# Combining the samples' attention branches as rows in four strips of a bank

**Profiler page.** The page is one execution under the profiler, slowest core; times in us unless marked ns, Lnnn a source line. Parts: engine busy times, 40 slices in busy tenths (PEclk is TensorE's granted clock), DMA queues, the critical chain, the costliest instruction groups (busy, mean ns, idle before and its releaser), DMA issues.

```text
span 1883.3 us, 29037 instructions
## 1 busy us (share of the span) xinstructions
PE 1778.7 (94%) x10616; PEld 1449.7 (77%) x10616; DVE 1330.4 (71%) x1812; ACT 925.6 (49%) x1271; POOL 78.6 (4%) x107
## 2 busy tenths in 40 slices
PE   8999988999999799999988888999999999999998
PEld 5775667999877578877655676888888888888774
DVE  4764877877465567768542365898888888888866
ACT  3333211000033246766455234777777878787553
POOL 0100010000100100000000001000000000000020
PEclk9999979999999789989889787999999999999999
DMA  5546455775661343333869355999999999999890
GB/s 199 197 156 164 105 126 183 262 265 157 190 224 45 140 135 110 115 108 117 287 235 362 124 190 186 359 389 383 371 366 385 390 365 367 378 397 367 302 317 25
DMA packets 191917, 449.47 MB, mean 239 GB/s; under 512 B 12115, under 2 KB 77903, under 8 KB 190426
## 3 DMA queue, kind: packets, MB, share of 16 engines
q1 hardware_dynamic: 183042, 405.31, 60.7%
q0 software_dynamic: 8768, 42.76, 7.1%
HBM read 433.40 MB, written 29.38 MB: 246 GB/s over the span
## 4 chain that ended last, share of the span: by engine, by line
PE 75%; DVE 5%; issue 3%; ACT 2%; DMA 1%; SPq 1%; DVEq 0%; ACTq 0%
PE bank L2810 67%; PE bank L2813 7%; ACT arena L3393 1%; SPq L2664 1%; DMA arena<-in_cache_nsa 1%; DVE arena L1791 1%; DMA ring<-in_cache_nsa 0%; DMA ring<-in_w_moe_gu 0%; ACT ring L3393 0%; DVE ring L2331 0%; DVE uT L3086 0%; DVE rtmp L3082 0%; DVE uT L1791 0%; DVE arena L945 0%; DVE arena L1729 0%
## 5 line engine op out<-in xcount | busy, mean ns | idle before, releaser
L2810 PE MATMUL bank<-arena_r 128*128 128x448 f32 (+3 forms) x3450 | 836.2, 350 | 11.4 <-DVE uT_r L3364 4.6
L2810 PEld LDWEIGHTS bank<-arena_r 128*128 128x128 f32 (+1 forms) x3450 | 619.7, 187 | 79.4 <-issue 18.5
L3393 ACT ACTIVATE arena_r<-ring 128x1792 fp32r<-128x1792 f32 (+3 forms) x232 | 370.4, 1613 | 200.8 <-PE bank L2810 190.6
L2130 DVE TENSOR_TENSOR ring_r<-ring,arena_r 128x1792 fp32r<-128x1792 f32 (+1 forms) x198 | 400.0, 2050 | 58.3 <-ACT arena_r L3393 57.1
L3393 ACT ACTIVATE arena<-bank 64x256 f32<-64x256 f32 (+11 forms) x416 | 176.0, 432 | 309.6 <-PE bank L2810 165.9
L2810 PE MATMUL bank<-arena 128*128 128x256 f32 (+16 forms) x1486 | 254.0, 365 | 7.4 <-ACT arena L3393 4.0
L2810 PE MATMUL bank<-ring_r,arena_r 128*128 128x448 f32 (+1 forms) x770 | 225.9, 374 | 0.0
L2810 PEld LDWEIGHTS bank<-arena 128*128 128x128 f32 (+9 forms) x1486 | 163.9, 165 | 68.5 <-issue 42.7
L2810 PE MATMUL bank<-arena_r,ring_r 128*128 128x264 f32 (+1 forms) x704 | 202.0, 287 | 0.0
L2130 DVE TENSOR_TENSOR arena_r<-arena,arena_r 128x1792 fp32r<-128x1792 f32 (+1 forms) x66 | 126.9, 1936 | 55.6 <-ACT arena_r L3393 54.2
L2810 PEld LDWEIGHTS bank<-ring_r,arena_r 128*128 128x128 f32 x770 | 144.7, 188 | 19.9
(11 more groups left out here) (468 smaller groups left out, 1714.2 us busy)
## 6 DMA issues: line engine op xcount, KB each, us to landing
ring<-in_w_moe_gu SPq DMA_DIRECT2D x132, 896.0 KB, 6.7
ring<-in_w_moe_d SPq DMA_DIRECT2D x55, 1024.0 KB, 6.9
ring<-in_cache_nsa SPq DMA_DIRECT2D x176, 256.0 KB, 4.4
arena<-in_w_moe_gu SPq DMA_DIRECT2D x44, 896.0 KB, 6.7
ring<-in_w_ffn_gu SPq DMA_DIRECT2D x22, 1024.0 KB, 7.7
arena<-in_cache_nsa SPq DMA_DIRECT2D x80, 256.0 KB, 5.9
ring<-in_w_in_a SPq DMA_DIRECT2D x8, 1536.0 KB, 8.4
ring<-in_w_ffn_d SPq DMA_DIRECT2D x8, 1408.0 KB, 7.7
```

The lines of the kernel that those rows point to most:

```text
L2130: V.tensor_tensor(unit_low(c), unit_slot(c), unit_high(c), ALU.subtract).then_inc(S("m_sp"), 1)
L2810: return nc.tensor.matmul(out, lhsT, rhs, start=first, stop=last, **kw_)
L3393: return nc.scalar.activation(out, in_, fn, **kw_)
```

**Old kernel.**

| | before |
|---|---|
| median of 3 runs | 1881.78 us (1879.88 to 1882.52) |
| profiled execution | 1883.3 us span |
| TensorE busy | 1778.7 us, 94% |
| VectorE busy | 1330.4 us, 71% |
| ScalarE busy | 925.6 us, 49% |
| chain that ended last | PE 75%, DVE 5%, issue 3%, ACT 2%, DMA 1% |

**Reference program.**

```python
p_c = masked_softmax(s_c, ...); o_c = einsum('tgrn,ngd->tgrd', p_c, v_cmp)     # compressed: 127 blocks
p_s = masked_softmax(s_s, ...); o_s = einsum('tgrm,tgmd->tgrd', p_s, v_sel)    # selected: 2048 past rows and the new one
p_w = masked_softmax(s_w, ...); o_w = einsum('tgrw,wgd->tgrd', p_w, w_rows[:, 1])   # window: 512 rows and the new one
out = einsum('btcn,btcnd->btnd', gates, stack([o_c, o_s, o_w]))                # 12 heads x 64, for each sample
xs = xs + concatenate([out, mem_attention], -1) @ w_out
```

**Change tried.** The combination yields rows: for each half of four samples one bank is the sum, with a sample in each strip of 32 rows (12 of them heads) and 256 columns. Into that bank go the compressed products, the products with the new rows, and the products of the factors with the partial sums. The bank is copied to SBUF and turned by two transposes, and four copies write the columns of `mixT`. The first half is samples 0 to 3 instead of 0 to 5, and its combination stands after the scores of sample 6. The turn of the compressed weights moves ahead of sample 4's values. Tiles of factors hold 12 heads where they held 32 columns, the last sample's partial sums are copied by ScalarE, and the load that waited for the compressed products is issued ahead of two other loads.

```diff
-        EARLY = 6
+        EARLY = TS // 2
...
+        osum = (rtmp[:, 0:256], rstd[:, 0:256])
...
+        o_sum = (bank[5][:, 0:256], bank[4][:, 0:256])
...
-            def compressed_values():
-
-                pe.wait_ge(*done("pct_ev"))
-                for b in range(TS):
-                    for j in range(2):
-                        m = mm(bank[3][:, NQ * b + 6 * j:NQ * b + 6 * j + 6], vcmp[0:NCMP, b, P * j:P * j + P],
-                               pcT[0:NCMP, b, 6 * j:6 * j + 6])
-                m.then_inc(S("oc_mm"), 1)
+            def compressed_values(half):
+
+                for s in range(4):
+                    b = 4 * half + s
+                    m = mm(o_sum[half][32 * s:32 * s + 32, :], pcT[0:NCMP, b, :], vcmp[0:NCMP, b, :], True, False)
+                return m
...
-            def combine(j, rows, new, samples, factors):
-
-                o, b0, n = bank[4][:, 6 * TS * j:6 * TS * j + 6 * TS], samples[0], len(samples)
+            def add_new(half, rows, new):
+
                 for br in range(2):
-                    mm(o[:, 6 * b0:6 * b0 + 6 * n], rows[:, 3 + 2 * br, P * j:P * j + P],
-                       new[:, br, b0:b0 + n, 6 * j:6 * j + 6], j + b0 + br == 0, False)
-                for b in samples:
-                    for br in range(2):
-                        a = 256 * br + P * j
-                        m = mm(o[:, 6 * b:6 * b + 6], o4[b][:, a:a + P], factors[:, br, b, 6 * j:6 * j + 6],
-                               False, j == 1 and br == 1 and b == TS - 1)
+                    mm(o_sum[half], new[:, br, :], rows[:, 3 + 2 * br, :], False, False)
+
+            def add_past(half, factors):
+
+                for br in range(2):
+                    for s in range(4):
+                        m = mm(o_sum[half][32 * s:32 * s + NQ, :], factors[:, br, s, :],
+                               o4[4 * half + s][:, 256 * br:256 * br + 256], False, br == 1)
+                return m
+
+            def turn_sum(half):
+
+                for j in range(2):
+                    a = (2 * P - 6) * j + P * half
+                    m = tr(bank[0][:, a:a + P], osum[half][:, P * j:P * j + P], P)
                 return m
...
                 turn_weights_s(b)
+                if b == EARLY:
+                    compressed_turn()
...
+                    if b == EARLY + 1:
+                        pe.wait_ge(*done("pct_ev"))
+                    if b == EARLY + 2:
+                        pe.wait_ge(*done("cm_s0"))
                     scores_s(b + 1)
-                if b == EARLY:
+                if b == EARLY + 1:
                     pe.wait_ge(*done("cm_g0"))
-                    pe.wait_ge(S("o_s"), EARLY)
-                    for j in range(2):
-                        combine(j, kvS[0:EARLY], fnew_0, range(EARLY), fmat_0)
-                    compressed_turn()
+                    compressed_values(0)
+                    add_new(0, kvS[0:EARLY], fnew_0)
+                    add_past(0, fmat_0).then_inc(S("cm_a0"), 1)
+                if b == EARLY + 2:
+                    compressed_values(1).then_inc(S("oc_mm"), 1)
...
             vals(TS - 1)
-            compressed_values()
             pe.wait_ge(*done("cm_f"))
...
             m.then_inc(S("cm_b"), 1)
+            add_new(1, kvS, fnew)
+            turn_sum(0)
             pe.wait_ge(*done("cm_g"))
-            pe.wait_ge(*done("oc_ev"))
-            pe.wait_ge(S("o_s"), TS)
-            for j in range(2):
-                m = combine(j, kvS, fnew, range(EARLY, TS), fmat)
-            m.then_inc(S("cm_o"), 1)
-
+            pe.wait_ge(*done("o_last"))
+            add_past(1, fmat).then_inc(S("cm_a"), 1)
+            pe.wait_ge(*done("cm_s"))
+            turn_sum(1).then_inc(S("cm_x"), 1)
...
+            def sample_columns():
+
+                src = bank[0][:, :].rearrange("p (j b h) -> p j h b", j=2, b=TS)
+                dst = mixT[:, :, TP:NT].rearrange("p (j i) b -> p j i b", j=2)
+                for n, (to, frm, i0, i1, c0, c1) in enumerate(((0, 0, 0, 2, 0, 3), (64, 64, 1, 3, 3, 6), (0, 64, 2, 3, 4, 5), (64, 0, 0, 1, 1, 2))):
+                    link(V.tensor_copy(dst[to:to + 64, :, i0:i1, :], src[frm:frm + 64, :, c0:c1:2, :]), "mixT" if n == 3 else None)
...
+            sp.wait_ge(*done("oc_mm"))
+            load(first_late)
             sp.wait_ge(S("pv_mm"), TS - 1)
             load(first_late + 1)
             load(first_late + 2)
-            sp.wait_ge(*done("oc_mm"))
-            load(first_late)
```

More of the change, by code:

```diff
@@ L49 @@
     "once_mm": (("mkT_mm0", 1), ("ms_pt0", 1), ("ms_o0", 1), ("ms_ot0", 1), ("gb_mm", 1), ("hn_mm", 1), ("hn_bc", 8), ("mkT_mm1", 1), ("qr_mm", 1), ("ms_o1", 1), ("ms_ot1", 1),
-                ("pc_s0", 1), ("pc_t", 1), ("pc_o", 1), ("im", 2), ("cm_t0", 1), ("cm_b0", 1), ("pct", 1), ("cm_t", 1), ("oc_mm", 1), ("cm_b", 1), ("cm_o", 1),
+                ("pc_s0", 1), ("pc_t", 1), ("pc_o", 1), ("im", 2), ("cm_t0", 1), ("pct", 1), ("cm_b0", 1), ("cm_a0", 1), ("oc_mm", 1), ("cm_t", 1), ("cm_b", 1), ("cm_a", 1), ("cm_x", 1),
                 ("rt", 1), ("cum", 1), ("m_row0", 1), ("ux_t", 1), ("xt", 2), ("xw_mm", 1), ("f_mm", 6)),
@@ L57 @@
         "bg_ev", "ub_l", "ms_q1", "q12", "ms_d1", "qr_ev", "ms_p1", "ms_pte1", "ms_oc1", "mixm1", "pc_d0", "pc_w", "pc_oe", "pz0", "pc_d", "pc_p", "imp", "sel", "pc_d1", "pc_p1", "imp1", "sel1",
-        "cm_d0", "cm_f0", "cm_g0", "pct_ev", "cm_d", "cm_f", "oc_ev", "cm_g", "mixT", "wo_l", "u4", "rank", "rt_d", "m_oh", "y_at",
+        "cm_d0", "pct_ev", "cm_f0", "cm_g0", "cm_s0", "cm_d", "cm_f", "cm_g", "cm_s", "mixT", "wo_l", "u4", "rank", "rt_d", "m_oh", "y_at",
         "m_ex", "f_w", "xh0", "xte0", "xh1", "xte1", "f_acc0", "f_acc1", "f_acc2", "f_ye1", "f_s0", "f_s1", "f_s2", "f_rc0", "f_y0", "f_rc1", "f_y1", "f_rc2", "f_y2")),
@@ L68 @@
     "once_act": (("ua_h", 1), ("ms_e0", 1), ("o_si", 2), ("uh", 8), ("ub_h", 1), ("gates", 3), ("ms_e1", 1), ("pc_e0", 1), ("pc_te", 1), ("pc_e", 2),
-                 ("cm_e0", 1), ("cm_e", 1), ("wo_h", 1), ("rt_e", 1), ("m_blk0", 1), ("ux_e", 1), ("xsi0", 1), ("xhc0", 1), ("xsi1", 1), ("xhc1", 1), ("f_wt", 1), ("xye", 1), ("xw", 1), ("f_ye0", 1), ("f_ss0", 1), ("f_ss1", 1), ("f_rs0", 1), ("f_ss2", 1), ("f_rs1", 1), ("f_rs2", 1)),
+                 ("cm_e0", 1), ("cm_e", 1), ("o_last", 1), ("wo_h", 1), ("rt_e", 1), ("m_blk0", 1), ("ux_e", 1), ("xsi0", 1), ("xhc0", 1), ("xsi1", 1), ("xhc1", 1), ("f_wt", 1), ("xye", 1), ("xw", 1), ("f_ye0", 1), ("f_ss0", 1), ("f_ss1", 1), ("f_rs0", 1), ("f_ss2", 1), ("f_rs1", 1), ("f_rs2", 1)),
 }
@@ L535, in build @@
         sel4 = area(P, TS, 8)
-        oc = area(P, TS, 2, 6)
         slc0 = place()
@@ L583, in build @@
         pc = area(NQ, TS, NSEG, base=flat_ring)
-        pcT = area(P, TS, NQ, base=flat_ring)
         imp = area(NKV, TS, 33, base=flat_ring)
@@ L589, in build @@
         assert place() <= 2 * SLOT
+        pcT = flat_ring[:, place() - TS // 2 * NSEG:place() - TS // 2 * NSEG + TS * 32].rearrange("p (b h) -> p b h", b=TS)
         scp = flat_ring[:, SLOT + SLOT // 2:SLOT + SLOT // 2 + 768].rearrange("p (i h n) -> p i h n", i=2, h=NQ)
@@ L624, in build @@
         sqf = sq.rearrange("p k n -> p (k n)")
-        oTsb = sqf[:, 1536:1632].rearrange("p (b j c) -> p b j c", b=TS, j=2)
         o4 = [sqf[:, 512 * i:512 * i + 512] for i in range(3)]
@@ L633, in build, with strips @@
         g8 = small[0:TS, 344:380]
[L635 to L639, removed]
-        EARLY = 6
[L642 to L647, removed]
+        EARLY = TS // 2
+        def strips(v):
+            return v.rearrange("p r (s h) -> p r s h", s=4)
+        ex8 = s4[0:TS, 0, 0:320].rearrange("p (r c h) -> p r c h", r=2, c=5)
+        el8 = s4[0:TS, 0, 320:416].rearrange("p (r c h) -> p r c h", r=2, c=4)
+        fnew = s4[0:TS, 1, 0:256].rearrange("p (r m) -> p r m", r=2)
+        fmat = s4[:, 1, 256:352].rearrange("p (r b h) -> p r b h", r=2, b=4)
+        m8, l8s, f8 = (s4[0:TS, 1, a:a + 24].rearrange("p (r h) -> p r h", r=2) for a in (384, 448, 512))
+        osum = (rtmp[:, 0:256], rstd[:, 0:256])
+        ex8_0 = mkvf[0:EARLY, 128:448].rearrange("p (r c h) -> p r c h", r=2, c=5)
+        el8_0 = rstd[0:EARLY, 0:96].rearrange("p (r c h) -> p r c h", r=2, c=4)
+        m8_0, l8s_0, f8_0 = (sqf[0:EARLY, a:a + 24].rearrange("p (r h) -> p r h", r=2) for a in (1536, 1560, 1584))
+        fmat_0 = sqf[:, 1632:1728].rearrange("p (r b h) -> p r b h", r=2, b=4)
+        fnew_0 = sqf[0:EARLY, 1728:1984].rearrange("p (r m) -> p r m", r=2)
+        o_sum = (bank[5][:, 0:256], bank[4][:, 0:256])
         def past_rows(b, c):
@@ L1329, in layer_b_pe @@
                         for br in range(2):
-                            m = tr(bank[4][:, 256 + EARLY * br:256 + EARLY * br + EARLY], mkvf[0:EARLY, P * br:P * br + P], EARLY)
+                            m = tr(bank[4][:, 256 + EARLY * br:256 + EARLY * br + EARLY],
+                                   ex8_0[:, br, 0:4, :].rearrange("p c h -> p (c h)"), EARLY)
```

(99 more changed lines are left out.)

**After the run.** The kernel now needs 0.9% less time.

The changed kernel takes 1865.66 us (median of 4 runs, 1861.2 to 1867.27) against 1882.15 us for the kernel before in the same comparison (4 runs): a ratio of 0.991, 95% interval 0.9896 to 0.9925. That is 16.5 us less, where 10.8 were forecast.

The account below looks back on a forecast made before the run. Page transfers set the pace while samples are processed; after the last pages land, TensorE carries the chain to the projection. 8.2 + 4.5 - 1.9 = 10.8 us saved: 1881.8 becomes 1871.0 us, range 1866.5 to 1876.0.

Parts of the forecast that it names:

- The wait for sample 7's weights to be turned: Behind the last sample's scores: early combination and compressed turn leave the gap, the turn begins near 1061, about 8.2 us saved.
- The end of the sample attention: From the turn of the last sample's weights to the end of the sample columns: 15.6 us becomes 11, 4.5 saved.
- The eight strip products: In the end of the sample columns: they replace pairs of many small products, 16 records at about 1.0 us.
- the two wide ones: In the end of the sample columns: two wide products as an added cost of 1 to 2 us.
- 1.9 us to be paid back: Before sample 4's values: the compressed weights' turn, moved ahead, delays release of sample 7's pages, up to 1.9 us lost.

**Why the kernel gained more than was predicted.**

The main cause of the 16.5 us is the shape of the products, not the place of the early combination. The kernel before combined its samples by many products with 128 x 128 weights and six columns; the change does the same sums with weights of 12 columns and 256 columns streamed, four samples side by side in the strips of a bank. With the new strips put back at the old place of the early combination the kernel took 1863.8 us, no more than the changed kernel's 1865.7; with 28 of the narrow products added to the changed kernel at that place it took 1869.1; with the narrow shape kept and only the early combination, of samples 0 to 3, moved ahead, 1879.7 against 1882.8 for the kernel before. The turn of the compressed weights and the compressed products moved as well, and no run put these back. Of the compressed products' 3.74 us in narrow form the strips alone would save about 2.5, an estimate from the 0.62 us that one half takes in strips. What the new place of the turn is worth stays open.

The forecast failed in two steps: it took off 1.9 us that were not paid, and it put the clock of the work behind the change, the projection above all (2.8 us), at nothing.

Step by step:

- **The wait for sample 7's weights to be turned, forecast 8.2 us shorter.** It became 8.2 us shorter (from the start of sample 6's values 16.82 us before, 8.59 after). The size was right; the reason given, that the work moves to where TensorE waits for pages, is only one of two that would do. In narrow form the early combination took 10.2 us there; in strips it fits into the wait for ScalarE's exponential, 3.6 us in the profile after, at the old place as well.
- **The end of the sample attention, forecast 4.5 us shorter (11 of 15.6 us left).** It took 10.88 us, 4.7 less. The eight strip products took 1.03 us where about 1.0 was estimated, the two wide ones 1.10 us at the low end of 1 to 2. That the total agrees so well is in part luck: sample 7's values, which the forecast left as they were, took 0.8 us longer at a lower clock (below).
- **1.9 us to be paid back, because the turn of the compressed weights delays the requests for sample 7's pages.** This term failed. At full clock the turn took 1.05 us, not the 1.87 that it took before at a lower clock, and the last pages landed at 1042.82 us, before at 1042.94. Sample 4's values did start 1.3 us later (1022.51 against 1021.20), and the transfers that followed made up for it: from there to the last landing 20.3 us passed, before 21.7. Four more kernels with the turn at its new place show 19.9 to 20.5. That the landings themselves agree to 0.1 us is in part luck, as in those five kernels they lie between 1040.1 and 1046.8 us. No run moved that turn by itself, so why the transfers caught up stays open.
- **TensorE's clock, not in the sum at all.** The durations from before were taken as prices without the clock at which they were measured. The projection's first twelve records took 5.65 us at a granted clock of 0.50 before and 2.94 at 1.00 after; the projection gained 2.8 us in the profiled executions without any change to it. That the clock can fall in a row of narrow products, where it does not in wide ones, was shown by two fillers at the same place: 96 records of six columns ran at a mean of 0.63 and made the changed kernel 1888.0 us; 48 records of 256 columns, as long at full clock, ran at 1.00 and made it 1877.2 us. Not every narrow row does it: in the kernel with the early combination moved ahead its 40 records ran at 1.00. The clock was at work inside the other terms too: 56 narrow records at 0.111 us would take 6.2 us, before they took 10.2, and the last 24 took 4.72 instead of 2.7. By this estimate (4.0 and 2.0, 0.8 for the turn of the compressed weights and 2.8 for the projection) about 9.6 of the 17.8 us between the profiles are time lost to the lower clock that is gone. Some came back: behind its wait for ScalarE the changed kernel ran at 0.55, and 32 records of sample 7's values took 3.57 us instead of 2.80.
- **The stretch behind the last pages' landing, not in the sum, 1.4 us shorter.** A small exponential of the early factors (0.44 us of ScalarE, between two copies of keys) no longer stands there, and the first keys were turned at full clock: TensorE's mean from 1043 to 1057 was 0.89 before and 1.00 over the stretch that answers to it after. Here the place counts: before, TensorE had waited 3.65 us for the pages; with the strips in that wait, 0.57. With the strips at the old place it waited 3.25 us and the stretch was 8.8 us long instead of 8.1; by this execution about 0.7 of the 1.4 us is the move.

Sum over the two profiles: 8.2 and 4.7 came close to the forecast 8.2 and 4.5, 1.9 was not paid back, and 2.8, 1.4 and 0.6 (behind the projection) were left out. The forecast of 1871.0 us was 5.3 us high, and the lower end of its range lay 0.8 us above the measured 1865.66.

The Trainium skill, on the page "TensorE: Matmul & The Clock Gate", section "LDWEIGHTS (loading the stationary operand)", prices a weight load by its columns alone, columns / 1.2 in ns: an estimate of 107 ns for 128 columns. The trace agrees while the clock is full: in the kernel with the 28 products added, eight narrow records, each with such a load, took 0.89 us, 111 ns each. At the lower clock they took 1.71 us, 213 ns each, and there the measurement decides. The same page's section "Packing small matmuls — row/col tiling" says that products in different column strips run at the same time and gives 2.38 times for three strips. Here four strips gave 3.4 times: 16 records in 1.03 us, 64 ns each, against 216 ns for a record of the wide filler, with full weights and as many columns (8 in 1.73 us).

**What to carry to other kernels.**

A product with full weights and six columns paid here for its weight load and little else (in the narrow filler the loads were busy for 14.78 of 14.80 us); turn such a product round, so that the few columns become the weights and the long side is streamed, and let several such products share the bank in strips, even if that needs a copy and a transpose more. Before a duration is used as a price, read the granted clock of its stretch: the long rows of narrow products cost twice here, in their own time and in that of the work behind them. Ask of a moved piece of work whether it got cheaper or only went elsewhere; the two can be told apart by putting the cheap form back at the old place.

**What was not expected of the hardware.**

TensorE's clock fell while it was busy without a gap: in the narrow filler 88 records filled 14.80 us of 14.80 at a mean of 0.63, and the products behind them ran at 0.50. Wide products at the same place ran at 1.00, although the stretch just before them, 1062.0 to 1066.0 us, was at 0.51. The low clock also came without narrow products. In the profiled execution with the strips at the old place a stretch in which TensorE was busy for 3.55 of 5.1 us ran at 1.00, the next, busy for 3.34 of 4.9, at 0.75, and the projection's first twelve records, at 0.59, took 5.06 us. The four runs of that kernel lie between 1862.49 and 1871.17 us. What decides in a given run whether the clock falls there stays open.
